# Key and value compression on 64x64 quarters of TensorE, inside one merged block

**Trace summary.** The page is one execution under the profiler, slowest core; times in us unless marked ns, Lnnn a source line. Parts: engine busy times, 40 slices in busy tenths (PEclk is TensorE's granted clock), DMA queues, the critical chain, the costliest instruction groups (busy, mean ns, idle before and its releaser), DMA issues. The chain is left out here.

```text
span 4247.0 us, 65977 instructions
## 1 busy us (share of the span) xinstructions
PE 3621.8 (85%) x24514; PEld 3322.3 (78%) x24514; DVE 1500.9 (35%) x3250; ACT 1081.8 (25%) x2124; POOL 374.9 (9%) x507
## 2 busy tenths in 40 slices
PE   4999999948999539968888877999788399999995
PEld 3999999938999539956665655777688299999994
DVE  5333333270111010024444445555631623232335
ACT  2212121121111010014433345444422321212122
POOL 1000000021000011013232300000000300000001
PEclk7999999978999869979998979999899699999997
DMA  2111111004433363248887711000053111111111
GB/s 78 40 49 40 49 40 46 28 0 133 121 92 92 138 209 119 89 159 312 303 303 287 283 56 40 6 6 6 20 157 114 30 40 41 44 44 44 40 44 42
DMA packets 293885, 401.78 MB, mean 95 GB/s; under 512 B 50197, under 2 KB 222614, under 8 KB 293638
## 3 DMA queue, kind: packets, MB, share of 16 engines
q1 hardware_dynamic: 255654, 309.55, 22.6%
q0 software_dynamic: 24368, 79.26, 5.3%
q10 hardware_dynamic: 13680, 10.72, 0.8%
HBM read 356.17 MB, written 47.27 MB: 95 GB/s over the span
## 5 line engine op out<-in xcount | busy, mean ns | idle before, releaser
L423 PE MATMUL ps<-f_hh,f_wh 128*128 128x364 f32 x2112 | 697.0, 330 | 81.7 <-DVE f_wl L368 81.7
L423 PE MATMUL ps<-f_hl,f_wh 128*128 128x364 f32 x2112 | 696.9, 330 | 0.0
L423 PE MATMUL ps<-f_hh,f_wl 128*128 128x364 f32 x2112 | 696.5, 330 | 0.0
L423 PEld LDWEIGHTS ps<-f_hh,f_wh 128*128 128x128 f32 x2112 | 398.4, 189 | 83.0 <-issue 83.0
L423 PEld LDWEIGHTS ps<-f_hl,f_wh 128*128 128x128 f32 x2112 | 399.0, 189 | 0.0
L423 PEld LDWEIGHTS ps<-f_hh,f_wl 128*128 128x128 f32 x2112 | 398.9, 189 | 0.0
L573 PE MATMUL ps<-pj_hh,pj_wh 128*128 128x364 f32 (+1 forms) x936 | 309.0, 330 | 52.3 <-DVE pj_wl L558 52.3
L443 PE MATMUL ps<-f_uh,f_wl 128*128 128x364 f32 x1056 | 348.6, 330 | 0.0
L443 PE MATMUL ps<-f_ul,f_wh 128*128 128x364 f32 x1056 | 346.6, 328 | 0.0
L443 PE MATMUL ps<-f_uh,f_wh 128*128 128x364 f32 x1056 | 345.9, 328 | 0.0
L368 DVE TENSOR_TENSOR f_wl<-f_raw,f_wh 128x1024 fp32r<-128x1024 f32 x132 | 157.2, 1220 | 506.0 <-ACT f_wh L342 484.6
(11 more groups left out here) (360 smaller groups left out, 5620.3 us busy)
## 6 DMA issues: line engine op xcount, KB each, us to landing
dpage<-cache_diff_kv SPq DMA_DIRECT2D x256, 512.0 KB, 7.4
f_raw<-ffn_w SPq DMA_DIRECT2D x132, 512.0 KB, 4.2
npage<-cache_nsa_kv POOLq DMA_DIRECT2D x256, 128.0 KB, 5.7
z_scratch<-pj_z POOLq DMA_DIRECT2D x38, 546.0 KB
pj_raw<-w_in SPq DMA_DIRECT2D x38, 512.0 KB, 4.2
pages<-cache_nsa_kv SPq DMA_DIRECT2D x96, 128.0 KB, 4.2
pages<-cache_nsa_kv POOLq DMA_DIRECT2D x80, 128.0 KB, 5.5
pages<-cache_nsa_kv ACTq DMA_DIRECT2D x80, 128.0 KB, 5.2
```

Source lines behind the costliest of these rows:

```text
L423: last = pe.matmul(G.ps[:, s + c, 0:CH], w[a][:, j % 3, k * P:(k + 1) * P], h[b][:, k, c * CH:(c + 1) * CH], start=(k == 0 and n == 0), st ...
```

**Timings so far.**

| | us |
|---|---|
| Three executions, median (lowest to highest) | 4259.23 (4250.98 to 4265.26) |
| Profiled execution, first to last instruction (span) | 4247.0 |
| What of the median lies outside that span | 12.2 |
| PE busy, of the span | 3621.8 (85%) |
| Matmuls of compression, busy | 257.0 |
| PE idle before the first of them | 41.0 |

**Computes.**

```python
def nsa_compress(kb, w1, b1, w2):
    hid = jax.nn.gelu(jnp.einsum('bnphd,pde->bnhe', kb, w1) + b1)
    return hid @ w2

blocks = kv4.reshape(B_, L // NSA_BLOCK, NSA_BLOCK, 4, NSA_KV_HEADS, HD)
ck = nsa_compress(blocks[:, :, :, 0], cmp_w1[0], cmp_b1[0], cmp_w2[0])
cv = nsa_compress(blocks[:, :, :, 1], cmp_w1[1], cmp_b1[1], cmp_w2[1])
```

**Modification.**

1. `w1` loses its zero corners: it is now 64 columns wide, with the same 64x64 weights in partitions 0 to 63 and 64 to 127. POOL's memsets in `project`, and the wait for them, are gone.
2. Each matmul of 128x128 becomes two of 64x64, one for each half of the partitions; with the two kinds that makes four for each d, each on another quarter of PE. Each half of the tokens writes into a PSUM bank of its own, each kind into its own half of the PSUM partitions. The loop is now over d outside and the kinds and halves inside. Banks alternate between chunks.
3. The gelu handles both kinds and both halves in one instruction of 128 x 192. The second weights are 64 rows deep.
4. `fill`, `gates`, `lambda_scale` and `sign` are no longer blocks of their own: their instructions stand in `compress`, spread over the engines' orders.
5. The buffer `pages` holds three chunks, and the loops are written out instead of being loops at run time. The prompt's 8 tiles are loaded by SP instead of POOL.

The core of the diff:

```diff
@@ project: load of w1
-                sp.wait_ge(w1_cleared, 2)
-                        part = slice(half * HD, (half + 1) * HD)
-                        sp.dma_start(G.w1[part, kind, :, part], G.cmp_w1[kind]).then_inc(w1_in, 16)
+                        sp.dma_start(G.w1[half * HD:(half + 1) * HD, kind, :, :], G.cmp_w1[kind]).then_inc(w1_in, 16)
@@ project: POOL
-                pool.memset(G.w1[half * HD:(half + 1) * HD, :, :, (1 - half) * HD:(2 - half) * HD], 0.0).then_inc(w1_cleared, 1)
@@ compress: page loads (n is the chunk, s the share of an engine)
+        def load(eng, which, n, s):
+            if n == last and s > 0:
+                return
+            if n >= SLOTS:
+                eng.wait_ge(multiplied, n - SLOTS + 1)
+            for p in range(0, SHARE, 8):
...
+                for i, page in enumerate(numbers):
+                    eng.dma_start(pages[:, n % SLOTS, s * SHARE + p + i, :, :, :].rearrange("t k h d -> t (k h d)"),
+                                  G.cache_nsa[bass.ds(page, 1), :, 0:2 * P].rearrange("a t n -> (a t) n")).then_inc(page_in[n % SLOTS][s], 16)
@@ compress: SP
+            sp.dma_start(G.pt[:], G.page_table).then_inc(pt_in, 16)
+            sp.dma_start(raw[:], G.z[Z_NG, 0:N_GATE, 0:SEQ]).then_inc(raw_in, 16)
...
+            sp.wait_ge(pt_in, 16)
+            load(sp, mybir.EngineType.SP, 0, 0)
+            sample_gates(sp, 0)
+            for n in range(1, CHUNKS):
+                load(sp, mybir.EngineType.SP, n, 0)
+                if n == 2:
+                    sp.wait_ge(sample_in, 16 * N_GATE)
+                    sp.dma_start(G.gates_s[ROWS:P, :, :], G.gates_s[0:ROWS, :, :]).then_inc(sample_in, 16)
@@ compress: PE
+            def hidden(n):
+                c, m = n % 2, valid(n)
+                for s in range(2 if n == last else 3):
+                    pe.wait_ge(page_in[n % SLOTS][s], page_count(n, s))
+                if n >= 2:
+                    pe.wait_ge(hid_done, n - 1)
+                for d in range(HD):
+                    for kind in range(2):
+                        for half in range(2):
+                            part = slice(half * HD, (half + 1) * HD)
+                            mm = pe.matmul(G.ps[kind * HD:(kind + 1) * HD, 2 * c + half, 0:m * KVH], w1[part, kind, d, :],
+                                           pages[part, n % SLOTS, 0:m, kind, :, d], start=(d == 0), stop=(d == HD - 1))
+                mm.then_inc(multiplied, 1)
+            def project_blocks(g):
+                pe.wait_ge(hid_done, 2 * g + 2)
...
@@ compress: ACT
+            act.wait_ge(pt_in, 16)
+            load(act, mybir.EngineType.Activation, 0, 1)
...
+            sample_gates(act, 1)
+            for n in range(1, SLOTS):
+                load(act, mybir.EngineType.Activation, n, 1)
+            act.wait_ge(stepped, 2)
+            act.activation(dots[:], dots[:], ACT.Exp).then_inc(exped, 1)
+            act.wait_ge(turned, 1)
+            act.activation(G.gates_t[:], G.ps[:, 6, 0:TILES * N_GATE].rearrange("p (i n) -> p i n", i=TILES), ACT.Sigmoid).then_inc(opened, 1)
+            act.wait_ge(sample_in, 16 * (N_GATE + 1))
+            act.activation(G.gates_s[:], G.gates_s[:], ACT.Sigmoid)
+            for n in range(CHUNKS):
+                first, m = (n % 2) * CHUNK, valid(n)
+                act.wait_ge(multiplied, n + 1)
...
+                               ACT.Gelu_apprx_tanh, bias=b1[:]).then_inc(hid_done, 1)
+                if n + SLOTS < CHUNKS:
+                    load(act, mybir.EngineType.Activation, n + SLOTS, 1)
```

More of the change, by code:

```diff
@@ L873, with compress @@
 CHUNK = TRIO * PAGES // 2
[L876 to L895, removed]
+CHUNKS = 2 * NB * PAGES // (2 * CHUNK) + 1
+SHARE = CHUNK // 3
+SLOTS = 3
+def compress(nc, G, tables, component):
+    npages = TRIO * PAGES
+    last = CHUNKS - 1
     with ExitStack() as ctx:
@@ L918, in _, with page_count, sample_gates @@
+        def page_count(n, s):
+            if n == last and s == 1:
+                return 16 * SHARE * (n // SLOTS) + 16
+            return 16 * SHARE * (n // SLOTS + 1)
+        def sample_gates(eng, odd):
+            for n in range(odd, NSA_H, 2):
+                for k in range(3):
+                    eng.dma_start(G.gates_s[n * TS:(n + 1) * TS, :, k],
+                                  G.z[Z_NG, n * 3 + k, ROW0:ROW0 + NS].rearrange("(b t) -> t b", t=TS)).then_inc(sample_in, 16)
         @block.gpsimd
@@ L920, in _ @@
             pool.memset(w2k[:], 0.0).then_inc(cleared, 1)
[L921 to L931, removed]
+            pool.wait_ge(pt_in, 16)
@@ L961, in project_blocks @@
-                pe.wait_ge(hid_done[1], g * 2 + 2)
-                for s in range(trio):
+                        pe.matmul(keys, w2k[:, h, :], hid[0:HD, half, :, h], start=(h == 0), stop=(h == KVH - 1))
+                for s in range(TRIO):
                     for half in range(2):
                         for h in range(KVH):
-                            last = pe.matmul(G.ps[half * PAGES:(half + 1) * PAGES, 3, s * P + h * HD:s * P + (h + 1) * HD],
-                                             hid[:, 1, s * PAGES:(s + 1) * PAGES, h], w2v[:, half, :], start=True, stop=True)
@@ L967, in project_blocks @@
-                last.then_inc(c_ready, 1)
-            pe.wait_ge(weights_in, 16 * 8)
-            with pe.Fori(0, rounds - 1) as g:
-                hidden(g, 0)
-                hidden(g, 1)
-                project_blocks(g)
-            hidden(rounds - 1, 0)
-            hidden(rounds - 1, 1, last=True)
-            project_blocks(rounds - 1)
+                            mm = pe.matmul(G.ps[half * PAGES:(half + 1) * PAGES, 5, s * P + h * HD:s * P + (h + 1) * HD],
+                                           hid[HD:P, half, s * PAGES:(s + 1) * PAGES, h], w2v[HD:P, :], start=True, stop=True)
@@ L2464, in step_kernel @@
                 G.pt = put("pt", [1, NB * PAGES], I32)
[L2465 to L2466 removed]
                 G.o_cmp, G.drop = put("o_cmp", [ROWS, NB, P]), put("drop", [P, NB, NBLK])
[L2468 to L2475 removed]
+                compress(nc, G, tables, component)
                 shelf.close()
```

212 lines of the change are left out of this document (67 added, 145 removed).

**Predicted.** PE bounds the kernel; the stage is its opening plus PE's work. 1553 + 5 x 21.25 + 14.9 + 9 + 7.5 = 1690.7 against 1833.45, 142.8 us less than 4259.2: 4116 us, range 4100 to 4140.

**Outcome.** The kernel now needs 2.8% less time.

The changed kernel takes 4134.54 us (median of 4 runs, 4129.78 to 4138.45), beside 4255.1 us of the kernel before (median of 4; a fourth execution, of 4245.98 us, has joined the three of the forecast's base); the ratio is 0.9715 [0.9692, 0.9738]. That is 121 us less where 143 were forecast. The time lies in the upper part of the forecast's own range, 4100 to 4140.

What follows compares the result with a forecast made beforehand.

Steps and rivals of the forecast that it cites:

- ACT's wait: Before the second product of chunks 0 and 1, PE waits about 9 us for ACT's second gelu, behind page loads.
- signs of being wrong: PE gaps ending with pages, a group of four taking 300 ns or more, or other stages changing by more than a few us.
- Opening: Compression's start: chunk 0's pages arrive earlier, so the first product starts at 1553 instead of 1571.56; 18.6 us less.
- First product, 332 ns a d: In compression, four quarters run beside each other: two groups of four at 166 ns each, 21.25 us a chunk.
- Rival 1: Parts on the same 64 partitions take turns, halves run together: 664 ns a d, 39 us less, 4220; chance 0.13.
- Last chunk, 233 ns a d: The first product's last chunk, with half the columns, goes at the issue pace: 14.9 us.
- pace of issue: The best pace for PE's records, 29 ns each from 24 short ones, so 233 ns for a d.
- Rival 2: Weight loads of parts with the same rows are not hidden: 548 ns a d, 73 us less, 4186; chance 0.09.
- the rule on weight loads: Trainium skill: a weight load overlaps a running matmul only on different row groups, so every pass pays two loads; given little weight.
- Rivals 3 and 4: First product: slow read goes away, 233 ns a d, 4097, chance 0.08; quarters run one after another, 1328 ns, 4454, chance 0.04.
- 12.2 us around the span: Time outside the profiled span, 12.2 us, added to a span of 4104 to give 4116 us.
- Three-chunk ring: The three-chunk page buffer keeps loads ahead: chunk 3 may load from 1574 and is wanted at 1628.

Runs made afterwards that it cites:

- experiment 1: Changed kernel with the moving operand's step at 256, 4, 8 and 16 bytes in chunks 0 to 3; 433 ns a d at 256, 179 at 4.
- the shift: Changed kernel with the value's features taken 32 later than the key's in all six chunks; 4119.30 us, ratio 0.9673.
- the sigmoid moved: Changed kernel with the value's features 32 later and ACT's second sigmoid put behind its last gelu; 4109.69 us, ratio 0.9657.
- experiment 2: Changed kernel with the chunk-by-chunk steps, key and value in turn, only row halves side by side; 645 ns a d at 256 bytes.
- experiment 4: Kernel before's padded 128x128 weights and two page buffers, with the merged block and a last chunk of 48 columns; 4250.57 us, ratio 0.9985.
- experiment 3: Changed kernel with the chunk-by-chunk steps, row halves in turn, only key and value side by side; 849 ns a d at 256 bytes.

**Why the prediction was right, and where it was not.**

The time was forecast right, in part by luck. The range allowed for 370 ns a d, and 433 came. Put into the forecast's sum without ACT's wait, 433 ns gives 1713.9 and 4139.7 us, at the very edge of the range; with the wait, 9 us more. The wait was gone only because PE was slower. Of the forecast's signs of being wrong none came: a group of four records takes 217 ns, not 300, no gap ends with pages after chunk 0, and other stages changed no more than they differ between executions. But the group's busy time is 153.8 us where 121 was to show.

- **Opening**: right. 1552.7 for 1553, 18.9 us for 18.6. Chunk 0's pages, not the gates, are what PE waits for.
- **First product, 332 ns a d**: the mis-sized term. It is 433 in all five wide chunks: 5 x (27.7 - 21.25) = 32 us more. The step that failed is "parts of the columns run fully beside each other": it was taken from rows whose parts read contiguous operands, and used for two parts that read the same partitions every 256 bytes. The first half of it held: the row halves, which had no row, run fully beside each other (161 ns for a pass), and the 166 ns of a pass are the step's price.
- **Rival 1** had the place right and the reason and size wrong: the two parts do not take turns (664 ns), they lose 30%, and by the distance of their addresses, as a shift of 16 features shows. The likeliest forecast and rival 1 were both written as all or nothing, and what came lay between them; a term for a partial loss was missing.
- **Last chunk, 233 ns a d**: the number was right (223) and its reason wrong, so this is luck. The pace of issue, 29 ns a record in the forecast, is at most 22.4 (128 records in 2.87 us, experiment 1). The 223 ns are the disturbed reads at half the columns (433 / 2 = 217): with the shift the same 48 columns take 184 ns a d between stops.
- **Rival 2 and the rule on weight loads**: refuted. In experiment 1 a d, 8 records with 8 loads, takes as little as 179 ns; the loads that rival 2 adds, 2 x 108 = 216 ns, would take longer alone. Quarters with the same rows hide their loads.
- **Rivals 3 and 4**: the slow read stayed, and nothing ran in turn.
- **ACT's wait, 9 us**: ACT's order does make PE wait, but the condition was missing and the size is luck. The wait shows only when PE is at the forecast's pace or faster: 9.41 us in experiment 1, 7.27 with the shift. What makes it is the sigmoid's stop for SP's copy, 6.8 to 7.8 us where the forecast left 2; the page loads between the first two gelus took 12.3 us for 15.8, and with the sigmoid moved they make PE wait no longer than for a gelu (0.51). With the shift PE itself was through with chunk 1 at 1603.7, not 1595.5. In the changed kernel the slower PE hides the wait, which gives back 9 of the 32 us. So 1690.7 + 32 - 9 = 1713.7, against 1713.9 measured; the remaining terms differ by 1 us or less and cancel (second product and gelu 2.4 us for 2.5 each time, last chunk 14.4 for 14.9).
- **"12.2 us around the span"**: wrong as a reading, without effect on the difference. The changed kernel's profiled execution took 4138.45 us with a span of 4136.9, so 1.5 us lie outside; the 12.2 were mostly the distance of one execution from the median.
- **Three-chunk ring**: no wait for pages in the changed kernel after chunk 0. At the restored pace chunk 1's pages are late by 1.2 to 2.6 us, which the forecast, with chunk 1 there in time, did not have.

**What to carry to other kernels.**

When matmuls are put on quarters of the array, look at what the parts that share partitions read: two streams with a long step can ask for the same place at once, and an offset between them, free where a sum may be taken in any order, gives the loss back (433 to 332 ns here). An engine that becomes faster uncovers waits, so a wait forecast at one pace is checked again at the pace that came. A price taken from rows whose operands are read in another pattern needs a term for what the pattern may cost: here the shapes spoke for 332 ns and the pattern made 433.

**What the runs showed of the hardware that was not expected.**

- **Price of a step for one pass of 96 columns**: 82 ns at 4 bytes, 87 at 8, 167 at 16 and 161 to 166 at 256 (experiment 2 and the earlier trace rows). The Trainium skill, "SBUF — State Buffer", section "Specifications (TRN2)", says that lines are 16 bytes and that two hits in a line are needed for the full rate. That agrees for one stream: 8 bytes are nearly free, and at 16 and 256, the wider steps tried, every number costs double.
- **Two streams from the same partitions**: with a step of 256 bytes, 212 to 217 ns for a pass at distances that are whole multiples of 256 bytes (512 and 24,576), 166 to 170 when shifted by 64 or 128 bytes more; nearly the same at either level of the granted clock. With a step of 16 bytes the distance of 24,576 costs nothing (168).
- **Granted clock**: narrow work on the whole array (48 columns, experiment 4: 0.58, then 0.50) and column parts alone (experiment 3: 0.50 to 0.62 but for a stretch of chunk 1) fell to the 1.2 GHz level; quarters of 48 columns, in the changed kernel, stayed at 1.00. At 0.50 a record of 48 columns on the whole array took 212 ns, about what one of 96 took at that level in the kernel before (213 to 228).
- **Straight-line code**: PE's code comes in packets of 16,384 bytes, one for about 128 matmul records with their weight loads. Where PE takes 128 records faster than the packets come (6.2 to 6.7 us apart in chunk 0 with full DMA engines, 3.5 to 4.0 in the last chunk without page loads), it stops, up to 3.7 us each time.
